# Moving all of a transformer kernel's activations to one distance from its weights, and splitting 512-column matmuls

## The chip, the cores and the metric

The kernel runs on one core of a Trainium2 chip. TensorE multiplies: a stationary operand of up to 128 x 128 is loaded into its array (a weight load, LDWEIGHTS, shown as engine PEld), and a moving operand then streams past it, column by column, into a PSUM bank (MATMUL, engine PE). VectorE (DVE) and ScalarE (ACT) do the elementwise work, SyncE (SP) issues the DMAs. The metric is the device time of one launch in microseconds; the median of three runs of the kernel before is 1042.84 (1041.01 to 1043.65).

## The reference

One sequence of 256 tokens with 1024 features goes through three layers' worth of blocks in float32. Cut to what matters:

```
x = x + mixed_attention(rms_norm(x)) @ w_out            # in: 3072 columns
x = x + cross_attention(rms_norm(x), rms_norm(mem)) @ w_co
x = x + (silu(h @ w_gate) * (h @ w_up)) @ w_down        # FFN, 2816 wide
x = rms_norm(x)
for layer in (0, 1):
    x = x + (attn_conv_mixer, gla_mixer)[layer](rms_norm(x))       # "hy", "gla"
    u = causal_depthwise_conv(rms_norm(x) @ w_up, taps) + bias     # conv FFN, 2 * 2816 wide
    gate, up = split(u);  x = x + (gelu(gate) * up) @ w_down
    x = x + sigmoid(rms_norm(x) @ w_gate) * (p[layer] @ w_proj)    # embedding
```

## The kernel before, in words

Features lie on the 128 partitions and tokens along the free axis, so an activation of 1024 features is 8 tiles of 128 x 256. All weights stream through in chunks of 128 x 2048 (16 blocks of 128 x 128), in the order of the list PHASES, into a ring of U = 3 slots. For each chunk ScalarE writes a rounded copy w_hi (type float32r), and VectorE the rest, w_lo = raw - w_hi. Activations are split in the same way into a high and a low part. A product is then three products: hi x hi, lo x hi and hi x lo.

`chunk` (L585) does this as a **triple**: for each of 8 feature tiles k and 2 output tiles f, three matmuls with 256 moving columns, into one half of one PSUM bank each, 48 matmuls a chunk. The bank is one of a ring of three, G. `chunk_both` (L611), `gated_chunk` (L705) and `up` inside `conv_ffn` (L905) do it as a **pair**: the high and the low part of a tile lie side by side in SBUF, so one matmul moves 512 columns past w_hi, and one of 256 moves the high part past w_lo. The 512 columns fill a whole bank, so a chunk takes two banks, and hi x hi and lo x hi come out in different halves that have to be added. `chunk_k` is the triple form for w_down, whose moving tiles are hid_hi and hid_lo; `chunk_tokens` has the activations stationary and the weights moving with 512 columns.

The pairs are in the first FFN (`gated_chunk`, 22 chunks), in the up halves of the two convolution FFNs (22 chunks each) and in the first three chunks of w_out, w_co and gla_out (`residual`). All else is triples.

To add the halves of a pair: in the convolution FFNs ScalarE copies the lower halves out (`low_halves`, tile conv_low), VectorE adds the upper ones (`whole`, tile conv_sum), which frees the banks (semaphore evicted), and only then scales by the norm factor rstd (`feed`, tile conv_in). In the first FFN the copies are gated_lo, the sums gate_z and up_z, and rstd is multiplied in two more instructions. In the residual phases VectorE adds both halves to x one after the other.

**Where things lie.** Weight slots start at multiples of 256 bytes from the place W_AT. The weights of some chunks (the set from `further`) lie 8 columns, 32 bytes, later in their slot. Activations lie in two areas A and B behind the weights, at A_AT and B_AT, both at multiples of 256 bytes from W_AT, with an offset for each tensor (`parts_at`), and in an area H that starts 192 bytes past such a multiple, with TR behind it. Taken as the moving operand's address less the stationary one's, modulo 256 bytes, this gives:

| products | distance before |
|---|---|
| memory keys, memory probabilities (attention to the memory) | 0 |
| chunk_tokens | 0 |
| triples of w_in, w_ck, hy_in, gla_in and the two gates (norm outputs IN, MEM, HY, GLA, P1, P2) | 32 |
| all pairs (X0, F1, F2; OUT, CO, GO with weights 32 bytes later) | 160 |
| hy_out (HO), last chunks of w_out, w_co, gla_out | 192 |
| w_cq (tile C), w_down (hid), projections of p | 192 |

**Order.** Every engine runs its own program in the order in which it is written; semaphores join them. In the convolution FFN, TensorE's loop does two up chunks, then the down chunk of two steps ago (LAG = 2); the first four up chunks come with no down chunk between them, and the norm sum is put into the middle of the second. `up` waits on evicted for the bank that the chunk two before it filled. VectorE's program for the first step splits two coming weight chunks (`split_at`), makes rstd (`token_norm`), adds and scales.

Of the kernel before, what the change touches and what calls it, by code (L numbers as in the profile page):

```python
# [23 lines left out]
F32R = mybir.dt.float32r  # L24
# [6 lines left out]
P = 128  # L31
# [58 lines left out]
FURTHER_COLS = 8  # L90
# [84 lines left out]
def program(nc, io, out):  # L175
    with ExitStack() as stack:
# [12 lines left out]
        raw = sb("raw", [U, CHUNK])  # L189
        w_hi = sb("w_hi", [U, W_SLOT], F32R)  # L190
# [13 lines left out]
        mem_both, MEM = parts_at("mem_both", B_AT + 32)  # L204
        out_both, OUT = parts_at("out_both", A_AT + 192)
        co_both, CO = parts_at("co_both", A_AT + 192)
        x0_both, X0 = parts_at("x0_both", B_AT + 160)
        hy_both, HY = parts_at("hy_both", A_AT + 32)
        ho_both, HO = parts_at("ho_both", B_AT + 192)
        f1_both, F1 = parts_at("f1_both", A_AT + 160)  # L210
        p1_both, P1 = parts_at("p1_both", B_AT + 32)
        gla_both, GLA = parts_at("gla_both", A_AT + 32)
        go_both, GO = parts_at("go_both", B_AT + 192)
        f2_both, F2 = parts_at("f2_both", A_AT + 160)
        p2_both, P2 = parts_at("p2_both", B_AT + 32)
# [38 lines left out]
        H_SIZE = 52 * 1024  # L254
# [3 lines left out]
        KB = 1024  # L258

# [6 lines left out]
        probs_m = (at("probs_m_hi", H + 44 * KB, [4, 512], F32R), at("probs_m_lo", H + 8 * KB, [4, 512], F32R))  # L266
# [13 lines left out]
        C = (at("c_hi", H + 32 * KB, [KT, T], F32R), at("c_lo", H + 44 * KB, [KT, T], F32R))  # L280
# [4 lines left out]
        hid_lo = at("hid_lo", H + 22 * KB, [FT, T], F32R)  # L285
        gate_z = at("gate_z", TR, [U, T])
        up_z = at("up_z", TR + 3 * KB, [U, T])
        gate_act = at("gate_act", TR + 6 * KB, [U, T])
        hid = at("hid", TR + 9 * KB, [U, T])
        gated_lo = at("gated_lo", H + 44 * KB, [U, 2, T])  # L290
# [6 lines left out]
        conv_low = at("conv_low", B_AT + 4 * KB, [2, 2, T])  # L297
        conv_sum = at("conv_sum", B_AT + 8 * KB, [2, 2, T])

        p_in = at("p_in", H + 44 * KB, [2, T])  # L300
        p_hi = at("p_hi", H + 46 * KB, [2, T], F32R)
        p_lo = at("p_lo", H + 48 * KB, [2, T], F32R)
# [50 lines left out]
        UP = [g_banks[:, 2 - 2 * u:4 - 2 * u, :] for u in range(2)]  # L353
# [19 lines left out]
        up_scaled, lo_copied = sem("up_scaled"), sem("lo_copied")  # L373
# [8 lines left out]
        gate_done, act_done, tap_done, conv_done = sem("gate_done"), sem("act_done"), sem("tap_done"), sem("conv_done")  # L382
        conv_fed = sem("conv_fed")
# [177 lines left out]
        def _(pe):  # L561
# [49 lines left out]
            def chunk_both(name, j, both, fresh):  # L611

                c, n = j + FIRST[name], j + FIRST_OUT[name]
                slot, pair = c % U, 2 * (j % 2)
                pe.wait_ge(lo_done, c + 1)
                for b in (pair, pair + 1):
                    acquire(b)
                for k in range(KT):
                    if fresh:
                        pe.wait_ge(x_split, count.next(x_split))  # L620
                    for f in range(2):
                        cols, to = slice(k * 2 * P + f * P, k * 2 * P + (f + 1) * P), D[pair + f]
                        mm(to, weights_of(w_hi, c, slot, cols), both[:, k, :, :].rearrange("p a t -> p (a t)"), k == 0, False)
                        last = mm(to[:, 0:T], weights_of(w_lo, c, slot, cols), both[:, k, 0, :], False, k == KT - 1)
                last.then_inc(chunk_done, 1)
                for b in (pair, pair + 1):
                    free_at[b] = (evicted, n + 1)
# [51 lines left out]
            def chunk_k(c, slot, moving, k0, first, final, to_x, tiles=range(KT)):  # L679
# [3 lines left out]
                order = [(h, f) for f in tiles for h in range(2)] if final else [(h, f) for h in range(2) for f in tiles]  # L683
# [21 lines left out]
            def gated_chunk(j, jm):  # L705

                c, n = j + FIRST["up0"], j + FIRST_OUT["up0"]
                slot, ring = (FIRST["up0"] + jm) % U, (FIRST_OUT["up0"] + jm) % U
                early = isinstance(j, int)
                pe.wait_ge(lo_done, j + FIRST["up0"] + 1)  # L710
                pe.wait_ge(evicted, n - (U - 1))
                if early and j < U:
                    acquire(ring)
                for k in range(KT):
                    if early and j == 0:
                        pe.wait_ge(x_split, count.next(x_split))
                    for f, bank in enumerate((G[ring], D[ring])):
                        cols = slice(k * 2 * P + f * P, k * 2 * P + (f + 1) * P)
                        mm(bank[:], weights_of(w_hi, c, slot, cols), x0_both[:, k, :, :].rearrange("p a t -> p (a t)"), k == 0, False)
                        last = mm(bank[:, 0:T], weights_of(w_lo, c, slot, cols), x0_both[:, k, 0, :], False, k == KT - 1)  # L720
                last.then_inc(chunk_done, 1)
                if early and j == 1:
                    norm_sum()
# [108 lines left out]
            residual("w_out", out_both, OUT)  # L832
# [51 lines left out]
            residual("w_co", co_both, CO)  # L884


            def ffn(moving):

                count.each(FT, gated_chunk)
                for j in range(FT - U, FT):  # L890
                    free_at[(FIRST_OUT["up0"] + j) % U] = (evicted, FIRST_OUT["up0"] + j + 1)

                def body(j, jm):
                    pe.wait_ge(hid_split, count.next(hid_split, 2))
                    first, final = (isinstance(j, int) and j == end for end in (0, COUNT["down0"] - 1))
                    tiles = (0, 1, 2, 3, 6, 7, 4, 5) if first else range(KT)
                    chunk_k(j + FIRST["down0"], (FIRST["down0"] + jm) % U, (hid_hi, hid_lo), j * 2, first, final, True, tiles)
                count.each(COUNT["down0"], body)

            def conv_ffn(layer, both):  # L900
# [4 lines left out]
                def up(p, u):  # L905
# [5 lines left out]
                    if early:  # L911
                        pe.wait_ge(evicted, FIRST_OUT[name] - 1 + u)
                        if u == 0:
                            acquire(STAT)
                    else:
                        pe.wait_ge(evicted, p * 2 + (FIRST_OUT[name] + u - 1))
                    for k in range(KT):
# [4 lines left out]
                        for f in range(2):  # L922
                            cols, to = slice(k * 2 * P + f * P, k * 2 * P + (f + 1) * P), UP[u][:, f, :]
                            mm(to, weights_of(w_hi, c, slot, cols), both[:, k, :, :].rearrange("p a t -> p (a t)"), k == 0, False)
                            last = mm(to[:, 0:T], weights_of(w_lo, c, slot, cols), both[:, k, 0, :], False, k == KT - 1)
# [20 lines left out]
                free_at[STAT] = (evicted, FIRST_OUT[name] + FT)  # L946
# [62 lines left out]
            conv_ffn(1, f1_both)  # L1009
# [91 lines left out]
            residual("gla_out", go_both, GO)  # L1101

            conv_ffn(2, f2_both)
# [4 lines left out]
        def _(act):  # L1108
# [245 lines left out]
            def gated_body(j, jm):  # L1354
# [3 lines left out]
                act.wait_ge(chunk_done, j + (FIRST["up0"] + 1))  # L1358
                for bank, f in ((G, 0), (D, 1)):
                    fn(gated_lo[:, jm, f, :], bank[(FIRST_OUT["up0"] + jm) % U][:, T:2 * T]).then_inc(lo_copied, 1)  # L1360
# [4 lines left out]
                act.wait_ge(gate_done, count.next(gate_done))  # L1365
# [87 lines left out]
            def conv_ffn(layer, ple_moving):  # L1453
# [11 lines left out]
                def low_halves(p, u):  # L1465

                    act.wait_ge(chunk_done, up_place(p, u) + (FIRST[name] + 1))
                    fn(conv_low[:, u, :, :], UP[u][:, :, T:2 * T]).then_inc(lo_copied, 1)

                def outer_taps(p, u):  # L1470

                    act.wait_ge(conv_fed, count.next(conv_fed))
# [17 lines left out]
                def body(p, _):  # L1490
                    if isinstance(p, int) and p == 0:
                        split_at(0, 2)
                        low_halves(0, 0)
# [123 lines left out]
        def _(dve):  # L1617
# [543 lines left out]
            def conv_ffn(layer, ple_moving):  # L2161
# [45 lines left out]
                def body(p, _):  # L2207
# [15 lines left out]
                    if isinstance(p, int) and p == 1:  # L2223
                        hidden()
                        whole(1, 1)
                        for u in range(2):
                            feed(1, u)
# [378 lines left out]
```

## Time and profile before

| | |
|---|---|
| median of 3 runs | 1042.84 us |
| profiled execution, its own time | 1043.09 us |
| its span, first to last instruction | 1041.3 us |
| matmuls, weight loads | 7330, 7330 |
| TensorE busy | 1033.1 us (99%) |
| VectorE busy | 863.1 us (83%) |
| ScalarE busy | 671.4 us (64%) |
| weights and other data moved by DMA | 186.91 MB, mean 179 GB/s |

Busy time is the union of an engine's instructions. Matmuls overlap in TensorE's pipeline, so its busy share says only that it never stands still. Lines are those of the kernel before; most instructions go through small helpers (L580 is every matmul, L1113 every ScalarE operation), so groups are told apart by the tiles they write and read.

### The profile page before, as it was taken

The numbers are of one execution on the slowest core, as the hardware profiler recorded it, in microseconds if no ns is written. First come the engines' busy times: TensorE is split into PE (matmuls) and PEld (weight loads), VectorE is DVE, ScalarE is ACT, GpSimd is POOL, SyncE is SP. The second block draws the span as 40 slices with busy tenths as digits, with TensorE's granted clock in tenths as the row PEclk, the third lists the DMA queues.
The fourth block names the chain that finished last, engine by engine and source line by source line (L and its number), as shares of the span: only waits on it lengthen the run. The fifth ranks groups of instructions, "written<-read, shape, count | busy, mean of one in ns | idle before, by whom it ended". The sixth has DMA issues, their size and how long they took to land.

```text
span 1041.3 us, 19061 instructions
## 1 busy us (share of the span) xinstructions
PE 1033.1 (99%) x7330; PEld 957.2 (92%) x7330; DVE 863.1 (83%) x1083; ACT 671.4 (64%) x952; POOL 2.7 (0%) x8
## 2 busy tenths in 40 slices
PE   9999999999999999999999999999999999999998
PEld 8988999898888999999899999999899889999998
DVE  6879986687787856999988888798998899888887
ACT  7666565466555446676786767675546688667673
POOL 0000000000000000000000000000000000000000
PEclk9999999999999999999999999999999999999999
DMA  9842463354555564544555655464333565555541
GB/s 344 274 164 82 166 230 131 121 197 167 181 194 199 173 234 161 191 130 163 215 183 202 211 187 176 166 220 164 121 122 122 172 234 176 195 205 200 188 147 71
DMA packets 30529, 186.91 MB, mean 179 GB/s; under 512 B 3735, under 2 KB 6520, under 8 KB 8840
## 3 DMA queue, kind: packets, MB, share of 16 engines
q1 hardware_dynamic: 29896, 185.05, 50.9%
q10 hardware_dynamic: 576, 1.05, 0.3%
q8 instruction: 41, 0.67, 0.3%
q14 instruction: 16, 0.13, 0.0%
HBM read 183.96 MB, written 1.34 MB: 178 GB/s over the span
## 4 chain that ended last, share of the span: by engine, by line
PE 91%; DVE 6%; ACT 2%; issue 1%; DMA 1%; SPq 0%; DVEq 0%; ACTq 0%
PE g L580 58%; PE d L580 32%; DVE w_lo L1627 2%; ACT w_hi L1113 1%; PE d L583 1%; DMA raw<-weights 1%; DVE x L1624 1%; DVE sq_sum L1624 0%; DVE p_both L1631 0%; DVE gla_both L1631 0%; DVE ple_z L1621 0%; DVE ple_mul L1621 0%; PE g L583 0%; ACT gla_both L1113 0%; DVE newton L1621 0%
## 5 line engine op out<-in xcount | busy, mean ns | idle before, releaser
L1627 DVE TENSOR_TENSOR w_lo<-raw,w_hi 128x2048 fp32r<-128x2048 f32 (+1 forms) x175 | 389.5, 2228 | 59.2 <-ACT w_hi L1113 58.9
L1113 ACT ACTIVATE w_hi<-raw 128x2048 fp32r<-128x2048 f32 (+1 forms) x174 | 324.7, 1871 | 58.2 <-PE d L580 36.8
L580 PE MATMUL g<-f_both,w_hi 128*128 128x512 f32 x704 | 245.7, 393 | 0.0
L580 PE MATMUL g<-f_both,w_lo 128*128 128x256 f32 x704 | 197.1, 280 | 0.0
L580 PEld LDWEIGHTS g<-f_both,w_hi 128*128 128x128 f32 x704 | 132.2, 188 | 28.7
L580 PE MATMUL d<-hid_hi,w_hi 128*128 (+1 forms) x528 | 146.7, 278 | 0.0
L580 PE MATMUL d<-hid_lo,w_hi 128*128 (+1 forms) x528 | 146.7, 278 | 0.0
L580 PE MATMUL d<-hid_hi,w_lo 128*128 (+1 forms) x528 | 146.6, 278 | 0.0
L580 PEld LDWEIGHTS g<-f_both,w_lo 128*128 128x128 f32 x704 | 132.4, 188 | 0.1
L580 PEld LDWEIGHTS d<-hid_hi,w_hi 128*128 128x128 f32 x528 | 99.2, 188 | 0.8
L580 PEld LDWEIGHTS d<-hid_lo,w_hi 128*128 128x128 f32 x528 | 99.7, 189 | 0.0
L580 PEld LDWEIGHTS d<-hid_hi,w_lo 128*128 128x128 f32 x528 | 99.1, 188 | 0.0
L580 PE MATMUL g<-x_both,w_hi 128*128 128x512 f32 x176 | 69.2, 393 | 0.0
L580 PE MATMUL d<-x_both,w_hi 128*128 128x512 f32 x176 | 68.9, 392 | 0.0
L1113 ACT ACTIVATE conv_low<-g 128x512 f32<-128x512 f32 x44 | 26.2, 594 | 59.1 <-PE g L580 59.1
L580 PE MATMUL g<-hy_both,w_hi 128*128 128x256 f32 x288 | 51.7, 282 | 0.0
L1113 ACT ACTIVATE conv_out<-conv_in,par 128x256 f32<-128x256 f32 x88 | 48.0, 594 | 5.2 <-DVE conv_in L1621 5.1
L580 PE MATMUL d<-x_both,w_lo 128*128 128x256 f32 x176 | 49.4, 280 | 0.0
L580 PE MATMUL g<-x_both,w_lo 128*128 128x256 f32 x176 | 49.2, 279 | 0.0
L580 PE MATMUL g<-in_both,w_hi 128*128 128x256 f32 x256 | 46.1, 283 | 1.3 <-DVE w_lo L1627 1.3
L580 PE MATMUL g<-gla_both,w_hi 128*128 128x256 f32 x256 | 46.3, 283 | 0.9 <-DVE gla_both L1631 0.9
L1624 DVE TENSOR_TENSOR conv_sum<-g,conv_low 128x512 f32<-128x512 f32 x44 | 30.3, 690 | 19.1 <-ACT conv_low L1113 18.1
(388 smaller groups left out, 2230.4 us busy)
## 6 DMA issues: line engine op xcount, KB each, us to landing
raw<-weights SPq DMA_DIRECT2D x168, 1024.0 KB, 4.7
bias_tab<-bias_dram SPq DMA_DIRECT2D x8, 192.0 KB, 7.7
x<-x_t ACTq DMA_DIRECT2D x4, 256.0 KB, 5.4
raw<-weights SPq DMA_DIRECT2D x4, 256.0 KB, 6.6
raw<-weights SPq DMA_DIRECT2D x2, 512.0 KB, 7.5
mem_t<-mem_t SPq DMA_DIRECT2D x1, 1024.0 KB, 9.9
out<-x SPq DMA_DIRECT2D x3, 256.0 KB, 2.1
hy_swap<-hy_qk SPq DMA_DIRECT2D x4, 128.0 KB, 6.0
```

The lines of the kernel that those rows point to most:

```text
L580: return pe.matmul(out, lhsT, rhs, start=start, stop=stop, skip_group_check=True)
L583: return pe.transpose(out, src, ident[0:n, 0:n])
L1113: return act.activation(out, in_, func, **kw)
L1624: return dve.tensor_tensor(out, a, b, ALU.add)
L1627: return dve.tensor_tensor(out, a, b, ALU.subtract)
```

## The change

All activations that the triples move now start 112 bytes past a multiple of 256 bytes from W_AT (DISTANCE), in A and B as well as in H (MOVED is what H's own 192 bytes leave to add). The token chunks' weights move from 32 to 112 bytes with their activations, so their distance stays 0; w_out, w_co and gla_out leave the set `further`. The tensors of the attention to the memory come to lie at distance 144 (mem_k and probs_m 112 bytes later, what moves past them unchanged). As 112 is no multiple of 32, `tiles_at` and `parts_at` take a place at the 32 bytes below and cut the first words off.

All pairs become triples into one bank. ScalarE's copies and VectorE's adds go; VectorE now multiplies out of the bank by rstd, and this instruction frees the bank. In the first FFN the norm sum goes from the end of the second chunk into its middle.

```diff
-FURTHER_COLS = 8
+DISTANCE = 112
+FURTHER_COLS = DISTANCE // 4
...
-    chunks |= {FIRST[name] + j for name in ("w_out", "w_co", "gla_out") for j in range(3)}
...
+        def tiles_at(name, offset, tiles):
+            first = offset % 32 // 4
+            room = at(name, offset // 32 * 32, [tiles * T + 8], F32R)
+            return room[:, first:first + tiles * T].rearrange("p (k t) -> p k t", t=T)
+
         def parts_at(name, offset):
-            both = at(name, offset, [KT, 2, T], F32R)
-            return both, (both[:, :, 0, :], both[:, :, 1, :])
-        in_both, IN = parts_at("in_both", A_AT + 32)
...
+            first = offset % 32 // 4
+            room = at(name, offset // 32 * 32, [KT * 2 * T + 8], F32R)
+            both = room[:, first:first + KT * 2 * T].rearrange("p (k a t) -> p k a t", a=2, t=T)
+            return both[:, :, 0, :], both[:, :, 1, :]
+        IN = parts_at("in_both", A_AT + DISTANCE)
...
+        MOVED = (DISTANCE - (H - W_AT)) % 256
...
-        mem_k = (at("mem_k_hi", TR + 8 * KB, [KT, T], F32R), at("mem_k_lo", TR, [KT, T], F32R))
+        mem_k = tuple(tiles_at(name, TR + DISTANCE + offset * KB, KT) for name, offset in (("mem_k_hi", 8), ("mem_k_lo", 0)))
...
-        hid_hi = at("hid_hi", H, [FT, T], F32R)
+        hid_hi = tiles_at("hid_hi", H + MOVED, FT)
...
-        UP = [g_banks[:, 2 - 2 * u:4 - 2 * u, :] for u in range(2)]
+        UP = [g_banks[:, 2 - 2 * u, :] for u in range(2)]
...
-            def residual(name, both, moving):
-                for j in range(COUNT[name] - 1):
-                    chunk_both(name, j, both, j == 0)
-                chunk(name, COUNT[name] - 1, (COUNT[name] - 1) % U, moving)
+            def residual(name, moving):
+                for j in range(COUNT[name]):
+                    chunk(name, j, j % U, moving, fresh=j == 0)
...
             def gated_chunk(j, jm):
...
+                fresh, second = (isinstance(j, int) and j == i for i in range(2))
+                chunk("up0", j, jm, X0, fresh, between=norm_sum, at_k=KT // 2 if second else None)
...
                         for f in range(2):
-                            cols, to = slice(k * 2 * P + f * P, k * 2 * P + (f + 1) * P), UP[u][:, f, :]
-                            mm(to, weights_of(w_hi, c, slot, cols), both[:, k, :, :].rearrange("p a t -> p (a t)"), k == 0, False)
-                            last = mm(to[:, 0:T], weights_of(w_lo, c, slot, cols), both[:, k, 0, :], False, k == KT - 1)
+                            cols, to = slice(k * 2 * P + f * P, k * 2 * P + (f + 1) * P), UP[u][:, f * T:(f + 1) * T]
+                            mm(to, weights_of(w_hi, c, slot, cols), moving[0][:, k, :], k == 0 and f == 0, False)
+                            mm(to, weights_of(w_hi, c, slot, cols), moving[1][:, k, :], False, False)
+                            last = mm(to, weights_of(w_lo, c, slot, cols), moving[0][:, k, :], False, k == KT - 1)
...
+                mul(gated_z[:, :, jm, :], bank_of("up0", j, jm), over(rstd[:], 2)).then_inc(evicted, count.one(evicted))
...
-                def whole(p, u):
...
-                    add(conv_sum[:, u, :, :], UP[u][:, :, 0:T], conv_low[:, u, :, :]).then_inc(evicted, count.one(evicted))
...
                 def feed(p, u):
-                    dve.wait_ge(evicted, p * 2 + (FIRST_OUT[name] + u + 1))
-                    mul(conv_in[:, u, :, 2:2 + T], conv_sum[:, u, :, :], over(rstd[:], 2)).then_inc(conv_fed, count.one(conv_fed))
+                    dve.wait_ge(chunk_done, up_place(p, u) + (FIRST[name] + 1))
+                    mul(conv_in[:, u, :, 2:2 + T], as_tiles(UP[u]), over(rstd[:], 2)).then_inc(evicted, count.one(evicted))
...
                     if isinstance(p, int) and p == 0:
                         split_at(0, 2)
-                        whole(0, 0)
                         split_at(0, 3)
                         token_norm(rstd, 0)
-                        whole(0, 1)
                         for u in range(2):
                             feed(0, u)
```

## Rows read from the trace of the kernel before

**Rows 1.** The profile page: busy time of the engines, and TensorE's granted clock by slices.
```profile
PE 1033.1 (99%) x7330; PEld 957.2 (92%) x7330; DVE 863.1 (83%) x1083; ACT 671.4 (64%) x952; POOL 2.7 (0%) x8
PEclk9999999999999999999999999999999999999999
```
**Rows 2.** The page's chain that ended last, shares of the span by engine.
```profile
PE 91%; DVE 6%; ACT 2%; issue 1%; DMA 1%; SPq 0%; DVEq 0%; ACTq 0%
```
**Rows 3.** The same chain in order of time: start us, us, engine, bank, line, count.
```profile
159.87 5.66 PE g L580 x48
165.54 5.76 PE d L580 x48
345.78 61.98 PE d L580 x530
534.33 11.11 PE g L580 x64
545.44 5.45 PE d L580 x48
792.93 11.21 PE g L580 x96
820.93 13.78 PE g L580 x96
992.60 21.77 PE d L580 x192
```
**Rows 4.** Two stretches of the first w_down, TensorE: us, busy us (matmuls), clock, DMA.
```profile
350.00:360.00 10.00, 10.00 (x90) 1.00 0.56 196
370.00:400.00 30.00, 30.00 (x257) 1.00 0.64 233
```
**Rows 5.** The timeline between those stretches: start us, us, engine, line, operation, tiles.
```profile
362.08 0.19 PEld L580 LDWEIGHTS d<-hid_hi,w_lo 128*128 128x128 f32 x1
...
362.26 0.19 PEld L580 LDWEIGHTS d<-hid_hi,w_hi 128*128 128x128 f32 x1
362.30 0.35 PE L580 MATMUL d<-hid_hi,w_hi 128*128 x1
```
**Rows 6.** Groups of the pairs by form: tiles, shape, count | busy us, mean ns.
```profile
L580 PE MATMUL g<-f_both,w_hi 128*128 128x512 f32 x704 | 245.7, 393 | 0.0
L580 PE MATMUL g<-x_both,w_hi 128*128 128x512 f32 x176 | 69.2, 393 | 0.0
```
**Rows 7.** The timeline at eight transposes, and at 48 plain products and what follows.
```profile
190.44 1.03 PE L583 MATMUL d<-const,scores_mem 128*128 128x128 f32 x8
...
783.80 5.52 PE L580 MATMUL d<-gla_s,gla_v 128*128 128x128 f32 x48
789.16 1.68 PE L580 MATMUL d<-sq,const 128*128 128x256 f32 x7
```
**Rows 8.** The page's groups that empty the convolution FFNs' banks.
```profile
L1113 ACT ACTIVATE conv_low<-g 128x512 f32<-128x512 f32 x44 | 26.2, 594 | 59.1 <-PE g L580 59.1
...
L1624 DVE TENSOR_TENSOR conv_sum<-g,conv_low 128x512 f32<-128x512 f32 x44 | 30.3, 690 | 19.1 <-ACT conv_low L1113 18.1
```
**Rows 9.** Eight turns of ffn1's loop: us, then PE, PEld, DVE, ACT, POOL busy.
```profile
534.33:666.70 132.37, 132.37 (x897) 121.64 (x897) 111.94 (x116) 93.89 (x125) 0.00 (x0) 1.00 0.56 197
```
**Rows 10.** ffn1's start: the chain in order of time, then VectorE's timeline.
```profile
494.92 8.55 PE g L580 x50
503.48 0.43 PE d L580 x2
503.91 24.96 PE g L580 x144
...
500.61 2.28 DVE L1627 TENSOR_TENSOR w_lo<-raw,w_hi 128x2048 fp32r<-128x2048 f32 x1
...
505.60 0.42 DVE L1668 TENSOR_SCALAR mean_sq<-d 128x256 f32<-128x256 f32 x1
...
507.42 0.43 DVE L1631 SCALAR_TENSOR_TENSOR rstd<-newton,rough 128x256 f32<-128x256 f32 x1
```

More of the change, by code:

```diff
@@ L296, in program @@
         conv_tap = at("conv_tap", B_AT, [2, 2, T])
[L297 to L302, printed above, removed]
+        p_hi, p_lo = (tiles_at(name, H + MOVED + offset * KB, 2) for name, offset in (("p_hi", 46), ("p_lo", 48)))
+        p_in = at("p_in", H + 50 * KB + 256, [2, T])
         ple_z = at("ple_z", TR, [2, 2, T])
@@ L677, in turn_scale, with chunk_k @@
                 fill(STAT, last, full_dve, drained_dve)
-            def chunk_k(c, slot, moving, k0, first, final, to_x, tiles=range(KT)):
+            def chunk_k(c, slot, moving, k0, first, final, to_x):
                 pe.wait_ge(lo_done, c + 1)
-                order = [(h, f) for f in tiles for h in range(2)] if final else [(h, f) for h in range(2) for f in tiles]
+                order = [(h, f) for f in range(KT) for h in range(2)] if final else [(h, f) for h in range(2) for f in range(KT)]
                 for h, f in order:
@@ L831, in _ @@
             turn_scale(rstd_mem, FIRST_OUT["w_ck"] + 1)
-            residual("w_out", out_both, OUT)
+            residual("w_out", OUT)
             for j in range(COUNT["w_cq"]):
@@ L883, in _ @@
                     turn_probs(h + 2)
-            residual("w_co", co_both, CO)
+            residual("w_co", CO)
             def ffn(moving):
                 count.each(FT, gated_chunk)
-                for j in range(FT - U, FT):
-                    free_at[(FIRST_OUT["up0"] + j) % U] = (evicted, FIRST_OUT["up0"] + j + 1)
                 def body(j, jm):
@@ L895, in body, with conv_ffn @@
                     first, final = (isinstance(j, int) and j == end for end in (0, COUNT["down0"] - 1))
-                    tiles = (0, 1, 2, 3, 6, 7, 4, 5) if first else range(KT)
-                    chunk_k(j + FIRST["down0"], (FIRST["down0"] + jm) % U, (hid_hi, hid_lo), j * 2, first, final, True, tiles)
+                    chunk_k(j + FIRST["down0"], (FIRST["down0"] + jm) % U, (hid_hi, hid_lo), j * 2, first, final, True)
                 count.each(COUNT["down0"], body)
-            def conv_ffn(layer, both):
+            def conv_ffn(layer, moving):
                 name = f"ffn{layer}"
@@ L1100, in _ @@
             gla_chunk(11)
-            residual("gla_out", go_both, GO)
-            conv_ffn(2, f2_both)
+            residual("gla_out", GO)
+            conv_ffn(2, F2)
             embedding(2, P2)
@@ L1364, in gated_body @@
                     ahead("up0", j, jm)
-                act.wait_ge(gate_done, count.next(gate_done))
+                act.wait_ge(evicted, j + (FIRST_OUT["up0"] + 1))
                 fn(gate_act[:, jm, :], gate_z[:, jm, :], ACT.Silu).then_inc(act_done, 1)
@@ L1719, in normalise, with residual @@
                 return mul(s[:, :, cols], s[:, :, cols], along(row_rec[:, t, :], width))
-            def residual(name, moving, gain, g0=0, split_first=True, both=True):
+            def residual(name, moving, gain, g0=0, split_first=True):
                 for j in range(COUNT[name]):
                     pair = x[:, 2 * j:2 * j + 2, :]
-                    if both and j < COUNT[name] - 1:
-                        dve.wait_ge(chunk_done, j + (FIRST[name] + 1))
-                        banks = d_banks[:, 2 * (j % 2):2 * (j % 2) + 2, :]
-                        add(pair, pair, banks[:, :, T:2 * T]).then_inc(dve_own, count.one(dve_own))
-                        dve.wait_ge(dve_own, count.sent[dve_own])
-                        add(pair, pair, banks[:, :, 0:T]).then_inc(evicted, count.one(evicted))
-                    else:
-                        add(pair, pair, bank_of(name, j, j % U)).then_inc(evicted, count.one(evicted))
+                    add(pair, pair, bank_of(name, j, j % U)).then_inc(evicted, count.one(evicted))
                     weights_first = 0 < j < COUNT[name] - 1
@@ L2158, in _ @@
             dve.wait_ge(dve_own, count.sent[dve_own])
-            residual("hy_out", F1, "ffn_norm_2", split_first=False, both=False)
+            residual("hy_out", F1, "ffn_norm_2", split_first=False)
             def conv_ffn(layer, ple_moving):
@@ L2218, in body @@
                             middle_tap(0, u)
-                        whole(1, 0)
+                        dve.wait_ge(dve_own, count.sent[dve_own])
+                        feed(1, 0)
                         convolved()
@@ L2224, in body @@
                         hidden()
-                        whole(1, 1)
-                        for u in range(2):
-                            feed(1, u)
+                        feed(1, 1)
                         split_at(2, 2)
```

111 lines of the change are left out of this document (24 added, 87 removed).

## The prediction

> **What bounds the kernel now.** I read the busy shares first, then the chain of waits, then the same chain in order of time, and only then single stretches of TensorE. TensorE is busy for 1033.1 us of 1041.3, VectorE for 863.1 and ScalarE for 671.4, and the granted clock is full (2.4 GHz) in all 40 slices [rows 1]. The chain that ended last lies on TensorE for 91% [rows 2], and its long pieces are back-to-back matmuls with no wait between them [rows 3]. So the time is the number of matmuls times the distance from one start to the next, which I call the pitch. The duration of a matmul (277 to 393 ns) is no measure of it, since two or three overlap; the pitch is a chain piece's length over its count.
>
> The pieces show that the pitch of the same matmul (128 stationary columns, 256 moving) depends on where its operands lie. I number places as the moving operand's address less the stationary one's, modulo 256 bytes, as the diff does:
> - place 0 (memory keys): 5.76 us / 48 = 120.0 ns
> - place 32 (norm outputs): 11.21 / 96 = 116.8 ns
> - place 192 (w_down's and the projection's moving tiles): 21.77 / 192 = 113.4 ns
> - place 192 again (the C tiles): 5.66 / 48 = 117.9 ns [rows 3]
>
> So a place sets a best pitch, and something else can spoil it. What that is shows in the first down projection. In the stretch 350 to 360 the row counts 90 matmuls, in 370 to 400 it counts 257; each count holds about two that merely reach into the stretch, so the pitch is 10/88 = 113.6 ns and then 30/255 = 117.6 [rows 4]. Between them, at 362.26, one weight load starts 0.18 us after the one before (a pitch is 0.11) and its matmul takes 0.35 us instead of 0.28 [rows 5]. One hiccup moved the stream from a fast to a slow rhythm, and it stayed there to the end of that piece at 407.8.
>
> A pair (512 moving columns, then 256) is at place 160 everywhere: 11.11 us for 64 matmuls, or 32 pairs, is 347.2 ns a pair [rows 3]. Three matmuls of 256 do the same work, and break even at 115.7 ns each. That is the whole question of this change.
>
> **Part 1: pairs become triples.** 1200 pairs exist: 704 in the two convolution FFNs, 352 in the first FFN (176 into each of its two sets of banks) [rows 6], and 9 chunks of 16, or 144, in three residual projections. Each costs 347.2 ns now and three pitches after. No row shows place 112, so I bound its pitch. From above: 120.0 ns, the worst place shown, or 117.9, the spoiled rhythm at a good place. From below: eight transposes of 128 columns take (1.03 - 0.27) / 7 = 108.6 ns each, 0.27 being one's own duration [rows 7]; nothing full-sized is quicker. Between them, 48 plain products of 128x128 run at (789.16 - 783.80) / 48 = 111.7 ns [rows 7]. I take 111.6, the nearest of these: an ordinary weight load for every matmul, hardly held up. The places themselves lean that way: 0, 32 and 192 (that is, 0, 32 and 64 bytes off, whichever way) give 120.0, 116.8, 113.4, about 3.3 ns less per 32 bytes; 112 is farther off still. A straight line would give 108.3, which the lower bound cuts off. Against it speaks the pair at place 160, which is 96 off: three times 108.6 would be 326 ns, and it takes 347.2. The line is a hint, not a law. Pairs: 1200 x (347.2 - 334.8) = 14.9 us gained.
>
> **Part 2: the other places move to 112.** The counts are chunks of 48 matmuls in the code:
> - place 32: 37 chunks, 1776 x (116.8 - 111.6) = 9.2 us
> - w_down in ffn1 and ffn2 and the two projections: 1152 x (113.4 - 111.6) = 2.1 us
> - w_down in the first FFN: 61.98 us / 530 = 116.9 [rows 3]; 528 x 5.3 = 2.8 us
> - C, ho and the last chunks of w_out and w_co: 480 x (117.9 - 111.6) = 3.0 us; the last of gla_out ran faster (13.78 us less 24 pairs, over 48, is 113.5 [rows 3]): 48 x 1.9 = 0.1
> - memory keys and probabilities go from place 0 to 144 (112 the other way): 96 x (120.0 - 111.6) = 0.8 us
>
> Together 18.0 us. The token chunks, where weights move and activations stand still, are at place 0 before and after: nothing. The 7680 matmuls of both parts give 7.7 us for every ns of pitch.
>
> A page speaks against all of this. The Trainium skill, "TensorE: Matmul & The Clock Gate", step-by-step section, says that TensorE reads moving data and weights through two independent ports, so that loading weights takes nothing from the running matmul; by it the place would not matter at all. The trace disagrees, 113.4 against 120.0 ns for one shape [rows 3]. The rule comes back as a rival below.
>
> **Part 3: evictions.** A pair leaves its sum in two places, so ScalarE copies one half and VectorE adds. After the change VectorE scales straight out of the bank. In the two FFN loops this takes 44 ScalarE copies of 594 ns and 44 VectorE adds of 690 ns away [rows 8]. In the loop VectorE is busy 111.94 of 132.37 us and ScalarE 93.89 [rows 9], so neither is the bound; a loop at 111.6 ns lasts 8 x 144 x 111.6 = 128.6 us, which still covers both. Gain: nothing. Were the cover gone, each us of VectorE above those 128.6 would come on top.
>
> **Part 4: a wait that is new.** Before, the add that empties a bank needs no norm factor; only the later scaling does. After, the scaling itself empties the bank, so the third up chunk of each convolution FFN, which reuses the first one's bank, waits for rstd. Before, TensorE goes through this place in one unbroken piece of 144 matmuls from 503.91 [rows 10]. After, VectorE's order is w_lo, w_lo, the norm chain, then the scaling. The first w_lo runs 500.61 to 502.89 [rows 10]; the second now follows at once, without the add between, and ends at about 505.1; mean to rstd takes 507.85 - 505.60 = 2.25 us [rows 10], so rstd is there at 507.35 and the bank is free 0.69 later, at 508.0. TensorE starts these chunks at 494.92 and finishes the second at 494.92 + 5.36 + 0.43 (norm sum) + 5.36 = 506.1 [rows 10]. TensorE stands for 1.9 us, twice: 3.8 us lost. It is 2.4 each if the norm chain starts no sooner than today (rstd at 507.85), and nothing if the second w_lo comes 2 us sooner. The rest of VectorE's queue behind the scaling (the next w_lo, the taps) is due a chunk later. In the first FFN the bank is wanted two chunks later and its norm sum moves half a chunk forward, so no wait there. Nothing is moved past a DMA queue.
>
> **Sum.** 14.9 + 18.0 - 3.8 = 29.1 us. From the profiled execution's own 1043.09 (span 1041.3 and 1.8 around it) this is 1014.0; the median of the runs shown is 0.25 lower, which rounds to the same 1014.
>
> **Rivals.**
> - *The good place is no better than 192.* The stream runs at 113.4, evenly: 1.8 ns x 7.7 us less gain, 1043.1 - 32.9 + 13.8 + 3.8 = 1028. For it: 113.4 is the best pitch that any row shows for this shape, and sixteen down pieces in the chain repeat it (5.45 us / 48 [rows 3]).
> - *Nothing is held up at all.* The pitch falls to 109.5, near the transposes: 2.1 ns x 7.7 more, so 998. For it: the trend over the places. Against it: the plain products at 111.7.
> - *The slow rhythm takes over (slower).* A wait tips the stream into 117.8 ns, as at 362 us, and with the pairs gone nothing tips it back; the down pieces that follow pairs are all fast today. The new wait of part 4 is just such a hiccup, at the head of each FFN loop. All at 117.8: 1043.1 - 32.9 + 6.2 x 7.7 + 3.8 = 1062. If only the two convolution FFNs (3168 matmuls) are caught, 29.1 - 19.6 leaves a gain of 9.5, 1034. It decides the sign once the mean pitch is over 115.4. Place 112 behaving like place 32 (116.8) would also end here: 1054.
> - *The place does nothing; the differences have another cause.* Triples stay as they are, former pairs become triples at 116.8: 1200 x (350.4 - 347.2) = 3.8, plus 3.8 of waits: 1051. This is what follows if moving and weights never meet; the page cited above has that rule.
>
> **How the numbers follow.** Forecast, 110.5 to 112.7 ns: 0.35. Nothing held up: 0.20. As good as 192: 0.20. Slow rhythm or a bad place: 0.16. Place without effect: 0.04. The remaining 0.05 is a mixture near the break-even pitch. Within 0.3% is what a measurement of this kernel cannot tell from no change, about 3 us. So faster 0.75, same 0.05, slower 0.20. The forecast's own range is 1006 to 1022. The range for 8 in 10 reaches down to a pitch of 109 (994) and up into the slower cases (1046); about 0.03 lie below and 0.16 above.
>
> **What would show it.** In the chain in order of time, an up-down body of 144 matmuls should last 16.1 us (now 11.11 + 5.45), and every long piece should have one pitch, whatever the tile. A piece at 117.8 beside one at 111 means the slow rhythm; 113.4 everywhere, the first rival. TensorE should wait once, for about 1.9 us, on VectorE's conv_in near the head of each convolution FFN; no such wait, and part 4 is wrong. The copies to conv_low and gated_lo are gone, with nothing of the end depending on them. I am wrong if former pairs cost over 347 ns as triples.

## The result and the profile after

The changed kernel takes 1033.91 us (median, 1033.79 to 1033.99), the one before 1042.89 beside it: a ratio of 0.9917, with a 95% interval of 0.9899 to 0.9934. So it is faster by 9 us, where I had forecast 29. The time lies inside the wide range (994 to 1046), but not inside the forecast's own (1006 to 1022), and the size of the gain does not hold.

The page of the changed kernel: busy time with shares of the span and instructions, TensorE's granted clock by slices, and the shares of the chain that ended last.
```profile
PE 1018.6 (99%) x8530; PEld 990.9 (96%) x8530; DVE 809.1 (78%) x964; ACT 642.1 (62%) x864; POOL 2.7 (0%) x8
PEclk9999999999999999999999999999999999999999
PE 78%; DVE 15%; ACT 4%; issue 2%; DMA 1%; SPq 0%; ACTq 0%; DVEq 0%
```
The 1200 pairs are now 3600 single matmuls (8530 against 7330), the clock is still full, and 54 us of VectorE and 29 us of ScalarE are gone [rows 1]. The chain's share on TensorE fell from 91% [rows 2] to 78% and VectorE's rose from 6% to 15%: my reading is that TensorE got a little quicker, so that in more places something else ends last.

The chain in order of time (start us, us, engine, bank, line, count), where it answers [rows 3] and the head of the second FFN:
```profile
159.22 5.50 PE g L585 x48
164.73 5.45 PE d L585 x48
342.25 55.77 PE d L585 x492
501.28 22.04 PE g L585 x192
528.76 10.88 PE g L585 x96
539.64 5.44 PE d L585 x48
984.06 21.76 PE d L585 x192
```
The long pieces without a wait have one pitch: 55.77/492, 10.88/96, 5.44/48 and 21.76/192 are all 113.3 ns. Pieces that begin behind a wait come out a little above it, as 22.04/192 = 114.8 at 501.28. The loop's body of 144 matmuls lasts 10.88 + 5.44 = 16.32 us; I had written 16.1 (16.56 before). The prediction's test says what that is: "113.4 everywhere, the first rival". The first w_down, which slipped into 117.6 ns before [rows 4], now holds 113.3 to its end.

The head of ffn1 in the chain of the stretch 482 to 507, and all that TensorE waited for in the span (us in total, times, longest):
```profile
495.96 2.29 DVE w_lo L1579
498.25 0.34 DVE mean_sq L1620
...
499.98 0.44 DVE rstd L1583
...
500.44 0.70 DVE conv_in L1573
...
501.28 5.83 PE g L585 x49
```
```profile
PE g L585 <- DVE conv_in L1573: 3.2, 2, 1.6
PE g L585 <- DVE mem_k_lo L1579: 1.7, 1, 1.7
PE g L585 <- DVE gla_both L1583: 1.2, 1, 1.2
PE d L585 <- DVE still L1700: 1.2, 1, 1.2
PE g L585 <- DVE w_lo L1579: 0.9, 2, 0.6
PE d L585 <- ACT hy_probs_t L1079: 0.8, 1, 0.8
PE d L585 <- DVE probs_m_lo L1579: 0.2, 1, 0.2
```
The new wait of part 4 is there as drawn: the second w_lo, the norm chain, rstd, conv_in, and only then TensorE; 1.6 us twice where I had 1.9. Two waits I did not foresee: 1.7 us on mem_k_lo and 0.8 on hy_probs_t. The same view of the kernel before has neither: there TensorE waits for w_lo (1.3 and 0.5 us), still (1.2), gla_both (0.9) and probs_m_lo (0.2). The page's group of the former pairs [rows 6] carries the wait for conv_in (count | busy us, mean ns | idle before, releaser):
```profile
L585 PE MATMUL g<-f_both,w_hi 128*128 128x256 f32 x1408 | 241.2, 275 | 3.2 <-DVE conv_in L1573 3.2
```

### The profile page after: what moved, and what is told of

The parts are those of the page before. It is cut to its first block, busy times and chain, and to the rows that moved or that the text cites. A ratio compares the mean times of both kernels' runs of the same rounds, so it can differ in the third digit from the quotient of the medians.

```text
span 1032.2 us, 21122 instructions
## 1 busy us (share of the span) xinstructions
PE 1018.6 (99%) x8530; PEld 990.9 (96%) x8530; DVE 809.1 (78%) x964; ACT 642.1 (62%) x864; POOL 2.7 (0%) x8
## 4 chain that ended last, share of the span: by engine, by line
PE 78%; DVE 15%; ACT 4%; issue 2%; DMA 1%; SPq 0%; ACTq 0%; DVEq 0%
PE g L585 57%; PE d L585 20%; DVE w_lo L1579 5%; ACT hy_scores L1079 1%; ACT w_hi L1079 1%; DVE x L1576 1%; DMA raw<-weights 1%; DVE sq_sum L1576 1%; DVE newton L1573 1%; DVE newton L1583 1%; PE d L588 0%; DVE gla_w L1573 0%; DVE p_both L1583 0%; DVE gla_o L1573 0%; ACT rough L1079 0%
## 5 line engine op out<-in xcount | busy, mean ns | idle before, releaser
L585 PE MATMUL g<-f_both,w_hi 128*128 128x256 f32 x1408 | 241.2, 275 | 3.2 <-DVE conv_in L1573 3.2
L585 PEld LDWEIGHTS g<-f_both,w_hi 128*128 128x128 f32 x1408 | 212.0, 188 | 3.6 <-issue 3.5
L585 PE MATMUL g<-f_both,w_lo 128*128 128x256 f32 x704 | 193.7, 275 | 0.0
L585 PE MATMUL g<-x_both,w_hi 128*128 128x256 f32 x704 | 120.0, 275 | 0.0
L585 PEld LDWEIGHTS g<-x_both,w_hi 128*128 128x128 f32 x704 | 106.0, 188 | 0.1
L585 PE MATMUL g<-x_both,w_lo 128*128 128x256 f32 x352 | 96.8, 275 | 0.0
L585 PEld LDWEIGHTS g<-x_both,w_lo 128*128 128x128 f32 x352 | 66.1, 188 | 0.0
L585 PE MATMUL g<-p_both,w_hi 128*128 128x256 f32 x256 | 44.2, 277 | 0.0
L585 PEld LDWEIGHTS g<-hy_both,w_hi 128*128 128x128 f32 x288 | 43.6, 188 | 0.6 <-DVE w_lo L1579 0.3
```

Source lines behind the costliest of these rows:

```text
L585: return pe.matmul(out, lhsT, rhs, start=start, stop=stop, skip_group_check=True)
```

## The experiments

In all of them a place is written (weights, activations), in bytes of the 256 that the diff counts. Pitches quoted without a row are means over starts of a chunk of 48.

### Is it the place or the form of the products?

Two by two: triples at the old places, pairs at 112, and part 2 by itself.

**e1_triples_old_places**
```diff
-FURTHER_COLS = DISTANCE // 4
+FURTHER_COLS = 8
-        X0 = parts_at("x0_both", B_AT + DISTANCE)
+        X0 = parts_at("x0_both", B_AT + 160)
 ...   (all other places as before the change)
```


> The changed kernel's triples and evictions, but every tensor and weight chunk at its place of before (0, 32, 160, 192). Theory A (the place sets the pitch, and only some places bring a disturbed stream back to the fast rhythm): pitches of before return, 116.8 at place 32, 113.4 or 117.8 at place 192, over 113.3 at place 160; time 1043 to 1055 us. Theory B (the pitch of 113.3 comes from the form alone, all matmuls now being alike and the pairs gone): 113.3 everywhere as in the changed kernel, time 1033 to 1035 us.

1055.11 us, ratio 1.0123 [1.0106, 1.0140]. Its chain: an up-down body of the FFN, and the first w_down.
```profile
350.72 62.19 PE d L586 x528
542.39 11.26 PE g L586 x96
553.65 5.46 PE d L586 x48
```
11.26/96 is 117.3 ns: at place 160 triples lose to the pairs they replace (3 x 117.3 = 352 against 347.2), and the first w_down is back at 117.8. The form alone does not bring 113.3; for triples the place sets the pitch.

**e2_pairs_at_112**
```diff
 (the kernel before, with)
-        f1_both, F1 = parts_at("f1_both", A_AT + 160)
+        f1_both, F1 = parts_at("f1_both", A_AT + DISTANCE)
 ...   (all 13 activations, C, hid and p likewise)
```


> The kernel before with its pairs and evictions, but all activations 112 bytes from the weights. Theory A: the triples outside the pairs run at 113.3, which is worth about 11 us, and no new waits come in; a pair costs 347 ns as before if the 512-column move is held up in its own way (time about 1032 us), or down to 215 + 113 = 329 ns if place 112 frees it too (about 1011 us). Theory B: triples stay at 116.8 to 117.8, time 1040 to 1044 us.

1046.97 us, 1.0041 [1.0027, 1.0055]: slower than before. The chain's FFN body:
```profile
549.88 11.29 PE g L590 x64
```
A pair rose from 347.2 to 11.29/32 = 352.8 ns, which neither theory had. The place that is good for triples is bad for pairs.

**f2_pairs_at_160**
```diff
 (e2, with)
-        f1_both, F1 = parts_at("f1_both", A_AT + DISTANCE)
+        f1_both, F1 = parts_at("f1_both", A_AT + 160)
 ...   (f2_both and x0_both likewise)
```


> Part 2 of the change alone: the pairs of the up and residual chunks stay as before (512 + 256 columns) and stay at 160 bytes; all other activations lie at 112. If pairs and triples add up: the pairs return from 353.4 to 347.2 ns (f_both 4.1 and x_both 2.3 us less than with pairs at 112), so 1047.0 - 6.4 = 1040.6 us, 2.3 us less than before, and the triples' part of the change is worth about 2 us at most, with the rest of the 9 us from the pairs' end. If the place of the triples was worth what its pitches say (hid0, in, mem, c, hy, ho, p, gla together some 7 us less in the changed kernel), it comes out at 1036 to 1038 us, and pairs' triples have the other 3.

1038.40 us, 0.9965 [0.9951, 0.9978]. So part 2 by itself brings 4.2 us (I had 18.0), and what f2 lacks, part 1 with part 4's wait, the other 4.5 down to 1033.91 (I had 14.9 - 3.8 = 11.1). The split is not quite clean: the 144 pairs of the residual phases lie at 112 in f2, which at e2's 352.8 ns is an estimated 0.8 us lost there (144 x 5.6 ns). Its pairs are at 11.09/32 = 346.6 ns, and TensorE's waits for mem_k_lo and conv_in are not there, while hy_probs_t's is:
```profile
563.16 11.09 PE g L590 x64
```
```profile
PE d L590 <- ACT hy_probs_t L1123: 0.8, 1, 0.8
```
The first two waits thus come with the triples, the third with part 2's places.

### What holds the pitch at 113.3?

**e3_short_moves**
```diff
-   mm(to, weights_of(w_hi, c, slot, cols), moving[1][:, k, :], False, False)
+   mm(to[:, 0:P], weights_of(w_hi, c, slot, cols), moving[1][:, k, 0:P], False, False)
 ...   (the third likewise)
```


> The changed kernel in which the second and third matmul of every triple move 128 columns instead of 256; the other half of those two products is left out. Theory L (113.3 ns is the time of one weight load, and the 256 columns hide behind it): pitch stays at 113.3, time within 2 us of 1034. Theory M (the moving columns or their meetings with the weights set the pitch): pitch of the short ones falls well under 111, time under 1010 us.

1227.26 us in one run, because the granted clock fell. Two stretches of its windows (us; busy and count of PE, PEld, DVE, ACT, POOL; clock; DMA), and the weight loads of the first in the timeline:
```profile
112.00:122.00 10.00, 10.00 (x90) 10.00 (x90) 8.79 (x13) 3.58 (x7) 0.00 (x0) 1.00 0.50 182
600.00:640.00 40.00, 40.00 (x189) 40.00 (x189) 15.69 (x18) 13.59 (x18) 0.00 (x0) 0.50 0.30 105
```
```profile
111.82 0.19 PEld L585 LDWEIGHTS g<-mem_both,w_hi 128*128 128x128 f32 x1
111.94 0.19 PEld L585 LDWEIGHTS g<-mem_both,w_lo 128*128 128x128 f32 x1
112.05 0.30 PEld L585 LDWEIGHTS g<-mem_both,w_hi 128*128 128x128 f32 x2
112.28 0.19 PEld L585 LDWEIGHTS g<-mem_both,w_lo 128*128 128x128 f32 x1
```
At full clock a third of the moving columns less bought nothing: 90 matmuls in 10 us again, as at 113.6 before [rows 4], and the loads start 0.11 to 0.12 us apart. Over whole loop bodies it is 114.5 ns (10.99/96); by starts, most of its chunks at full clock take 113.4 to 114.5.
```profile
1050.62 10.99 PE g L585 x96
```
So the columns don't pace the stream: with fewer of them the weight loads follow each other no faster. What holds the loads at this step is not shown; the 48 plain products of the prediction still run at 111.7 in the changed kernel.

At 1.2 GHz (clock 0.50) it is 40/189, some 213 ns, with TensorE busy all through. What it did just before the longest such stretch, and how that begins:
```profile
526.50:536.50 10.00, 8.36 (x73) 8.20 (x72) 9.38 (x12) 6.19 (x5) 0.00 (x0) 1.00 0.71 252
536.50:546.50 10.00, 10.00 (x52) 10.00 (x53) 4.96 (x8) 4.55 (x10) 0.00 (x0) 0.57 0.48 169
```
TensorE had just waited 1.6 us for conv_in when the clock fell. But the changed kernel has the same wait (8.69 us busy from 491 to 501) and keeps full clock, and an earlier fall of e3, at 456, has no wait in the 10 us before it. So a wait alone does not explain it, and why the clock fell is left open.

The Trainium skill, "TensorE: Matmul & The Clock Gate", section "LDWEIGHTS", gives P/1.2 ns for a weight load of P columns, and section "Back-to-back issue gap" gives 262 cycles at full clock as the gap of a matmul of 256 moving columns by itself; as estimates from these, 106.7 and 109 ns. By them my 111.6 would have been possible. No chunk of full triples in any run here goes below 113.3, so the measurement decides.

### What is special about 112?

**s1_all_16_later**
```diff
+SHIFT = 16
-    return FURTHER_COLS if isinstance(c, int) and c in FURTHER else 0
+    return FURTHER_COLS if isinstance(c, int) and c in FURTHER else SHIFT // 4
 ...   (every activation at DISTANCE + SHIFT)
```


> The changed kernel with weights and activations both 16 bytes later: every distance between what moves and what stands still is as in the changed kernel, every address is another. Theory D (only the distance counts): 113.3 ns a matmul after at most a chunk, token chunks at 233 ns, time 1033 to 1035 us. Theory P (the address itself counts, 112 being a good one): triples over 115 ns, time over 1045 us.

1073.12 us, 1.0298 [1.0278, 1.0319]. The distance is 112 as in the changed kernel, and its chain shows 120.0 ns in up and down alike (11.52/96, 5.76/48):
```profile
616.88 11.52 PE g L586 x96
628.40 5.76 PE d L586 x48
```
So the distance alone does not decide, as the prediction's count of places assumes.

**s2_many_places** (weights at 0, eleven other places for the thirteen tensors) and **s3_distance_128**
```diff
-        IN = parts_at("in_both", A_AT + DISTANCE)
+        IN = parts_at("in_both", A_AT + 64)
 ...   (MEM 96, OUT 128, CO 48, X0 80, HY 120, HO 224, F1 96, P1 144, GLA 208, GO 16, F2 128, P2 176)
```
```diff
-DISTANCE = 112
+DISTANCE = 128
```


> The changed kernel with thirteen tensors at thirteen places from 16 to 224 bytes instead of 112 (C, hid and p stay at 112). If 112 is a lucky place, most others show 116 to 120 ns a matmul; if a whole region around 128 is good and only the places near 0 and 256 are bad, as the rows at 0, 32 and 192 of before suggest, then 80 to 176 show 113.3 and 16, 48, 224 more. No place can be under 113.3 if that is the weight load's own time.

> The changed kernel with a distance of 128 instead of 112 everywhere. If a region around 128 is good: 113.3 ns and 1033 to 1035 us. If 112 alone frees the stream: pitches of 116 to 118, 1050 to 1060 us.

1060.85 us (one run) and 1066.69, 1.0236 [1.0216, 1.0257]. By starts, the thirteen tensors of s2 run at 116.7 (16), 117.8 (64), 118.3 (48, 224), 118.6 (128), 118.7 (144), 119.1 to 119.3 (208, 176) and 119.9 to 122 ns (80, 96, 120); hid, left at 112, stays at 113.3 to 114.4. In s3 everything at 128 takes 118.6 to 120. No region around 112 is good; among the places tried it stands by itself. In the chain of s2, F1 at 96 (120.0 ns):
```profile
543.15 11.52 PE g L585 x96
```

**t1_both_moved** and **t2_more_places**
```diff
-    return FURTHER_COLS if isinstance(c, int) and c in FURTHER else 0
+    return SHIFTED.get(c, 0) // 4 if isinstance(c, int) else 0
+for _name, _shift in (('w_in', 32), ('w_ck', 128), ('w_out', 64), ('w_co', 192), ('hy_in', 8), ('hy_out', 64), ('gla_in', 96), ('gla_out', 240)):
+    SHIFTED.update({FIRST[_name] + j: _shift for j in range(COUNT[_name]) if FIRST[_name] + j not in FURTHER})
-        CO = parts_at("co_both", A_AT + DISTANCE)
+        CO = parts_at("co_both", A_AT + 304)
 ...   (this is t1; one pair of places for each phase, as the expectations list)
```


> Weights and activations of the static phases both move, the distance of 112 bytes kept: w_in and IN by 32, w_ck and MEM by 128, w_co and CO by 192, hy_in and HY by 8, hy_out and HO by 64, gla_in and GLA by 96, gla_out and GO by 240; w_out alone moves by 64 with OUT left at 112; the FFN and gate phases keep weights at 0 with F1 at 108, F2 at 116, P1 at 104, P2 at 240, X0 at 4. Theory 'distance within a block' (the distance decides as long as the weights start on a multiple of 32 or 64 bytes; moving all by 16 broke that): the phases moved by 32, 64, 96, 128 and 192 keep 113.3 ns a triple, those moved by 8 and 240 go to 117 to 120; w_out (distance 48) goes to 118. Theory 'absolute' (only weights at 0 with activations at 112 are good, since which bank or word both fall in decides): all the moved phases are at 116 to 120. Fine places: under 'one word' only 112 is good, so 104, 108, 116 are at 117 to 120; under 'a window of a few words' 108 and 116 keep 113.3. Time 1045 to 1060 under 'distance within a block', 1055 to 1068 under 'absolute'.

> The same question with other pairs (weights, activations): w_in 64 and IN 176; w_ck 0 and MEM 368 (112 + 256); w_out 128 and OUT 112; w_co 256 and CO 368; hy_in 112 and HY 0 (the sign turned); hy_out 4 and HO 112; gla_in 16 and GLA 112; gla_out 48 and GO 192 (the pair that mem_k showed 113.6 ns at); F1 240, F2 368, P1 8, P2 100, X0 100 with weights at 0. Theory 'period 256': 368 answers as 112 does (MEM, CO, F2 at 113.3). Theory 'longer period or no period': these are at 117 to 120. Theory 'distance within a block': IN at 113.3, OUT, HY, HO, GLA and GO slow; theory 'weights do not count, the activations' place does': OUT, HO and GLA (activations at 112) stay at 113.3. X0 and P2 at 100 and P1 at 8, F1 at 240: 117 to 120 under every theory but 'a window'. Time 1045 to 1060.

1064.82 and 1052.10 us, one run each. Stretches of t1: CO at (192, 304), HO at (64, 176), HY at (8, 120), GO at (240, 352); then of t2: CO at (256, 368), HO at (4, 112), GO at (48, 192).
```profile
201.00:222.00 21.00, 21.00 (x188) 21.00 (x187) 13.10 (x16) 12.08 (x15) 0.00 (x0) 1.00 0.38 123
486.00:502.00 16.00, 16.00 (x143) 16.00 (x143) 13.69 (x15) 9.82 (x12) 0.00 (x0) 1.00 0.62 213
413.50:424.00 10.50, 10.50 (x87) 10.50 (x86) 10.11 (x14) 9.91 (x17) 0.00 (x0) 1.00 0.32 106
822.00:838.00 16.00, 16.00 (x135) 15.97 (x134) 12.18 (x15) 9.96 (x13) 0.00 (x0) 1.00 0.59 198
```
```profile
201.00:222.00 21.00, 21.00 (x187) 21.00 (x187) 13.10 (x16) 12.00 (x15) 0.00 (x0) 1.00 0.39 124
477.00:497.00 20.00, 20.00 (x169) 20.00 (x168) 17.79 (x20) 12.36 (x17) 0.00 (x0) 1.00 0.44 158
813.00:834.00 21.00, 21.00 (x177) 21.00 (x176) 16.01 (x21) 13.08 (x16) 0.00 (x0) 1.00 0.47 158
```
Less the two or three matmuls that reach into a stretch, that is 113 ns for the first two of t1 and 124 and 121 for its others, 113.5 for t2's CO and 120 for its others. Six shifts of both by a multiple of 32 bytes keep the good pitch (32, 64, 96, 128, 192 and 256); the shifts by 8, 16 and 240 lose it, though the distance is 112 in all. In the chains, f2's FFN at 368 (112 + 256) in t2 runs at 10.88/96 = 113.3 and f1's at 240 at 117.2, and t1's at 108 and 116 at 11.52/96 = 120.0 and 11.68/96 = 121.7:
```profile
557.08 11.25 PE g L588 x96
892.05 10.88 PE g L588 x96
```
```profile
544.07 11.52 PE g L588 x96
899.52 11.68 PE g L588 x96
```
"Distance within a block" and "period 256" hold, with a block of 32 bytes; "absolute" and "the activations' place alone" fall (HO and GLA with activations at 112 and weights at 4 and 16 take 120). Four bytes to either side of 112 cost 7 and 8 ns. Not settled is why; nor why the memory keys, which lie at the same two places as t2's GO, take 113.6 ns where GO takes 120.

### What the waits are worth

**e4_norm_first**
```diff
-                        if early and u == 1 and k == KT // 2:
+                        if early and u == 1 and k == 2:
                         split_at(0, 2)
+                        token_norm(rstd, 0)
+                        feed(0, 0)
                         split_at(0, 3)
-                        token_norm(rstd, 0)
-                        for u in range(2):
-                            feed(0, u)
+                        feed(0, 1)
```


> The changed kernel with the norm chain of each convolution FFN made earlier: the norm sum stands at feature tile 2 of the second up chunk instead of 4, and VectorE makes rstd and empties the first bank before it splits the second weight chunk. If the wait of TensorE on conv_in is what it looks like, both waits (3.2 us, about 4 us with the slow restart after them) go: 1029.5 to 1031 us. Rival: another wait takes its place (the split weights for the fourth chunk come late): 1033 to 1035 us.

1031.27 us, 0.9898 [0.9881, 0.9915]. The wait for conv_in is gone from the list, which now begins with mem_k_lo, and the span is 1029.0, 3.2 us shorter, as much as the two waits were. In the chain, the piece of 192 matmuls that started at 501.28 behind the first of them starts at 499.68:
```profile
PE g L585 <- DVE mem_k_lo L1579: 1.7, 1, 1.7
```
```profile
499.68 22.04 PE g L585 x192
```

**s4_norm_first_tokens**
```diff
 (e4, with)
-            ahead("w_ck", 3, 0)
             pair_lo("w_ck", 2, mem_k)
             pair_lo("w_ck", 3, mem_k)
+            ahead("w_ck", 3, 0)
 ...   (token products' weights at 0, 224 and 176)
```


> The kernel with the early norm chain, with two more edits: the low parts of the memory keys are taken out of their banks before the next weights are split (the wait on mem_k_lo, 1.7 us, should shrink to about 1), and the token chunks' weights lie at other places: in w_in 112 bytes ahead of the activations, in w_cv 112 behind them, in gla_in 64 behind. If the token chunks' 233 ns come from their distance 0, they fall to 216 to 228 ns, 1 to 4 us in all; together 1026 to 1030 us. If they are held up by something else, 233 stays and the time is 1030 to 1031 us.

1034.19 us, 0.9927 [0.9911, 0.9944], 3 us worse than e4. The wait for mem_k_lo is gone, but the waits for w_lo rose from 1.1 us in e4 to 3.3, and the time lost in long gaps between starts grew in w_out's chunks from 2.0 to 3.0: emptying mem_k_lo sooner makes the weights behind it late.
```profile
PE g L587 <- DVE w_lo L1581: 3.3, 2, 2.6
```
In gla_both's chunks it grew from 2.9 to 4.5, and this is no wait. TensorE is busy, at half its clock:
```profile
716.50:719.50 3.00, 3.00 (x16) 3.00 (x15) 2.90 (x6) 0.00 (x0) 0.00 (x0) 0.50 0.72 232
```
e4 does 29 matmuls in the same stretch, at full clock. The trace of e2 has such a drop there too (clock 0.72 from 724 to 730). What brings it on is not shown, so this part of the loss can't be put down to the edit. The token products took 233, 233 and 227 ns.

**f1_norm_first_w176**
```diff
 (e4, with)
-FURTHER_COLS = DISTANCE // 4
+FURTHER_COLS = 176 // 4
```


> The version with the norm ahead of the gates (norm_sum after the second pass, 1031.3 us), and alone of the rest the weights of the 512-column token products at 176 bytes instead of 112, where the run with several token places had them at 227 ns against 233. Theory 'place': the token products of w_in, w_cv and gla_in go to 227 ns, some 0.9 us less in all, 1030.4 us. Theory 'the token place is not worth its side effects' (in the run with three token places the gla_both stalls grew by 1.6 us): gla_both's stalls grow to 4.5 us again and the time is 1031 to 1033.

1029.94 us, 0.9884 [0.9869, 0.9899]: the fastest version; that it beats e4 shows in the traces alone, since the intervals overlap. All token products are at 227 ns and their three groups 1.1 us shorter. The piece of the chain that holds 48 of them along with 96 matmuls of triples, in the changed kernel and in this one:
```profile
26.79 22.14 PE g L585 x144
```
```profile
26.78 21.80 PE g L585 x144
```
gla_both's gaps stay at 2.9 here, at full clock, with gla_in's token weights at 176 as in s4: it was not that place that raised them in s4.

## Why the prediction was wrong, point by point

**Reading of the bound: right.** Time is count times pitch, and the pitch hangs on the place (e1 against the changed kernel: the same instructions, 21 us apart). The Trainium skill's rule of two independent read ports ("TensorE: Matmul & The Clock Gate", step-by-step section), by which I said the place would not matter, does not carry to these products: s1 moves nothing but addresses and costs 39 us.

**The step that failed: "I take 111.6, the nearest of these: an ordinary weight load for every matmul, hardly held up."** It measured 113.3. The row came from 48 plain float32 products of another shape, where no row showed that a triple's own weight loads can follow each other that fast; e3 shows that they come no faster, 113.4 to 114.5 ns, even when the columns are fewer. I had the right number in hand: 113.4 in sixteen down pieces, an even stream at what I called a good place, is not a stream held up a little but the lowest pitch that any run here shows for full triples. By the prediction's own 7.7 us a ns that is 7680 x 1.7 = 13.1 us too much, split over parts 1 and 2. The line over places (3.3 ns per 32 bytes), called "a hint, not a law", leaned the choice to the low side; s2 shows 116.7 to 122 ns all along it, and s3 118.6 to 120 at 128, where the line is lowest. That the place of this change is a good one at all was luck as far as these reasons go: 4 bytes to either side the pitch is over the break-even of 115.7.

**The first rival** ("no better than 192") is what happened, and its 1028 us is still 6 low. The rest, by sums over each group of tiles of the distance from one start to the next, in the trace before and after, is 6.9 us against the same groups at 113.3:
- w_out 1.3: its triples now take their banks from the ring that w_ck has just filled, and wait 1.7 us for mem_k_lo
- gla_both 1.1: 0.6 in longer gaps between starts (2.9 us for 2.3), the rest in chunks that after a wait start at 114 to 116 ns before they settle
- token products 0.9, **costed "nothing"**: 230 to 233 ns instead of 227, weights and activations at 112. That they "are at place 0 before and after" is one more case where the distance did not tell (f1 gives it back)
- hy_probs_t 0.8: a wait for ScalarE that f2 has too; that TensorE comes there earlier and ScalarE does not is my reading
- gla_out 0.6, w_in 0.6, and 1.6 in all others together, most of them first chunks after a wait (5.56 to 5.60 us instead of 5.44)

13.1 + 6.9 = 20.0, and 29.1 - 20.0 = 9.1, the difference of the spans.

**Part 3: right.** Copies and adds are gone from the page and VectorE is 54 us less busy, but the loop's body still lasts its 144 pitches, as it did before: the evictions were not its bound.

**Part 4: right in place and mechanism,** 3.2 us for 3.8; e4 takes it away and gains it back. But the same question, who else empties a bank of that ring, I asked only for the FFNs; w_out had the same new wait at 1.7.

**The other rivals.** "Slow rhythm" did not come: after every wait the stream falls back to 113.3 within a chunk, and pieces at 117.8 appear only at other places (e1). That this rival's half case has 1034 us, the time measured, is a coincidence: both convolution FFNs run at 113.3. "Nothing held up" falls with e3. "Place does nothing" falls with e1 and s1.

## What to carry to other kernels

When a stream runs evenly at one pitch and another row shows a lower one for a different shape, take the even pitch as the floor until the shape in question has been seen below it. Where operands of back-to-back matmuls lie is worth a look on the chip, both addresses and not only their distance, with one kernel that gives each phase another pair of places. Before lost time is called a wait, read the granted clock of that stretch (s4). And when a change moves sums to other banks, ask at each place that uses the ring who has to empty it, not only where it was meant to help.

## What the hardware showed that I had not expected

- A matmul of a triple takes 113.3 to 124 ns by nothing but addresses. Of the places tried with the weights on a multiple of 32 bytes, only 112 (and 368) gave 113.3 throughout; 108 and 116 gave 120.0 and 121.7.
- The best place is not the same for all forms: of those tried 112 is best for triples, 160 is 6 ns a pair better for 512 + 256 columns, and the token products take 230 to 233 ns at (112, 112) and 227 at (176, 112).
- With two matmuls of three cut to half their columns (e3), the granted clock went from 2.4 to 1.2 GHz for long stretches, in which TensorE was busy throughout: 1227 us for less work. The longest began right behind a wait of 1.6 us, which the changed kernel has too without losing its clock.
